# Respacing the pieces of the next tile's front behind the expert gathers of a transformer block

## The chip, the cores and the metric

One core of a Trainium2 chip runs the whole program. The metric is the time of one execution on the device in microseconds (us); lower is better. Engines are named as the profile names them: PE is the matrix engine (PEld its weight loads), DVE the vector engine, ACT the scalar engine, POOL the GpSimd engine, SP the sync engine, which only issues DMAs.

## The reference

The block takes 512 tokens of width 1024. Its first half is a pooling mixer beside an indexed sparse attention, its second half a product-key expert layer. All of it is float32.

```python
D_MODEL, SEQ, PEER_HEADS, PEER_KEYS, PEER_TOPK = 1024, 512, 8, 128, 16
h = rms_norm(x, norm1_g[l]) * (1 + sc1) + sh1
u, q, k, v, qi, ki, wi = jnp.split(h @ w_in[l], IN_SPLITS, axis=-1)
...  # pool_mixer(u); sparse_attention: top 128 keys by an indexer, softmax over them, per head
x = x + g1 * (jnp.concatenate([pool_out, attn_out], axis=-1) @ w_out[l])
h2 = rms_norm(x, norm2_g[l]) * (1 + sc2) + sh2
# peer_ffn(h2): per token and head
q = (xb @ wq).reshape(PEER_BLOCK, PEER_HEADS, 2, half)
s = jnp.einsum('thpd,hpnd->thpn', q, sub_keys)
s1, i1 = lax.top_k(s[:, :, 0], PEER_TOPK); s2, i2 = lax.top_k(s[:, :, 1], PEER_TOPK)
top_s, pos = lax.top_k(cand, PEER_TOPK)   # of the sums s1 + s2
ug = u_tab[eid]; a = gelu(jnp.einsum('td,thkd->thk', xb, ug))
vg = v_tab[eid]; y = jnp.einsum('thk,thkd->td', g * a, vg)
x = x + g2 * y
```

Each token picks 8 x 16 = 128 experts, and each expert is a row of u and a row of v, 8 KB together. For 512 tokens that is 537 MB of gathered rows.

## The kernel before, in words

The tokens lie in four tiles of 128 (tile 0 to tile 3). The program first makes the projections of all tiles, then the **front** of tile 0 alone: attention, output projection, second norm and the choice of experts. Then it runs the expert layer in 512 **slots** s, one per token, 128 to a tile. A slot is one indirect DMA of 1 MB issued by POOL (L540, 128 rows of 8 KB, one per expert, into one of NB = 7 buffers `ring`), then one product on DVE against the token's row (L1419, 1024 wide, with its sum in `dots`), a Gelu (L1039) and a scaled copy into `lhs` (L1048) on ACT, and four matmuls on PE (L833) which add the 128 weighted v rows into `acc`. When PE is done with a buffer it tells POOL (`v_used`), and POOL issues the gather that is 7 slots on. Twice in four slots PE also spreads half a token row into `H` (L817, `make_row`) and ACT copies it to `hrow` (L1031, `copy_row`), from which DVE's next products read.

Behind these slots the front of the next tile is made: tile 1's behind the slots of tile 0, and so on; behind tile 3's slots there is none. A front is cut into PIECES = 71 pieces. Every engine runs its program in order, and on each of them `front_piece(j, n)` stands right behind the work of the slot that a table gives to piece n; the slot is the same on PE, ACT and DVE. Semaphores join the parts of a piece. In the groups below, names such as END+4 mean piece 39 + 4:

- IDX (pieces 0 to 9): indexer scores, and TOP (10 to 26): 16 rounds of `max` and `match_replace` on DVE (L1250, L1251) that find the 128 keys. W, the number of keys, is 256, 384 and 512 for tiles 1, 2 and 3.
- ATT (27 to 38): eight heads in pairs. An odd piece has DVE add the bias (L1263) and ACT take the exponentials of two heads (L958); an even one has PE transpose them (L702) and ACT copy them out (L967). The Exp and the Gelu of the slots use different tables of ACT, so each pair costs two table loads. Products with the values (L710) follow.
- END (39 to 49): DVE normalises the attention (END, L1272 to L1279), PE turns it (L717) and multiplies with w_out (END+4, END+5, L727), DVE adds and norms (END+6, END+7), PE and DVE turn and modulate (END+8 to END+10, L734, L1305, L743).
- PEER (50 to 70): 16 pieces with 16 matmul instructions each in the trace (8 products in float32) for the expert queries (L767), and on DVE four groups g of four pieces from PEER+5 on: `top_of_blocks` (the 16 best of four score blocks), nothing, `top_sums`, and `pick` (the expert numbers). The last pick makes the list that the next tile's gathers read.

The table is WEIGHT. Piece n stands at the slot that the sum of the weights before it gives:

```python
for n in range(PIECES):
    s_at = SLOTS * (j - 1) + 1 + (SLOTS - 12) * sum(WEIGHT[:n]) // sum(WEIGHT)
```

So a piece's weight is the distance to the piece after it, and only ratios count. A front always lies in slots 1 to 114 or so of the tile.

Of the kernel before, what the change touches and what calls it, by code (L numbers as in the profile page):

```python
# [54 lines left out]
IDX, TOP, ATT, END, PEER, PIECES = 0, 10, 27, 39, 50, 71  # L55
# [1 line left out]
OUT_PROJ = (END + 4, END + 5)  # L57
BEHIND_FIRST = {END + 1: (("pool", 0),), X2: (("qi", 0),), PEER + 4: (("qi", 1),), PEER + 8: (("pool", 1),),
                PEER + 12: (("qi", 2),), PEER + 16: (("qi", 3), ("pool", 2), ("pool", 3))}
WEIGHT = [5] * TOP + [8] * (ATT - TOP) + [10] * (END - ATT) + [14] * (PEER - END) + [16] * (PIECES - PEER)  # L60


def constants():
# [21 lines left out]
def hymba_block(nc, x, c, ada_w, ada_b, norm1_g, w_in, pool_w, pool_scale, pool_out_g, q_norm_g,  # L85
# [5 lines left out]
    with ExitStack() as ctx:  # L91
# [299 lines left out]
        for j in range(1, NT):  # L391
            for n in range(PIECES):
                s_at = SLOTS * (j - 1) + 1 + (SLOTS - 12) * sum(WEIGHT[:n]) // sum(WEIGHT)
                behind.setdefault(s_at, []).append((j, n))
# [1064 lines left out]
```

## Time and profile before

| | |
|---|---|
| median of 3 runs | 1640.58 us (1640.07 to 1646.21) |
| the profiled execution: its own time | 1642.21 us |
| its span, first to last instruction | 1640.3 us |
| gathers: number, bytes | 512, 536.90 MB |
| DVE busy, share of the span | 1086.0 us, 66% |
| PE busy, share of the span | 1183.6 us, 72% |
| ACT busy, share of the span | 537.6 us, 33% |
| mean granted clock of PE | 0.856 |

The span is what the records cover; 1.9 us of the execution lie outside it. A busy share is a mean over the span, in which the first 300 us are the projections and the rest the slots.

### The profile page before, as it was taken

The numbers are of one execution on the slowest core, as the hardware profiler recorded it, in microseconds if no ns is written. First come the engines' busy times: TensorE is split into PE (matmuls) and PEld (weight loads), VectorE is DVE, ScalarE is ACT, GpSimd is POOL, SyncE is SP. The second block draws the span as 40 slices with busy tenths as digits, with TensorE's granted clock in tenths as the row PEclk, the third lists the DMA queues.
The fourth block names the chain that finished last, engine by engine and source line by source line (L and its number), as shares of the span: only waits on it lengthen the run. The fifth ranks groups of instructions, "written<-read, shape, count | busy, mean of one in ns | idle before, by whom it ended". The sixth has DMA issues, their size and how long they took to land.

```text
span 1640.3 us, 24411 instructions
## 1 busy us (share of the span) xinstructions
PE 1183.6 (72%) x8629; PEld 449.4 (27%) x8629; DVE 1086.0 (66%) x2834; ACT 537.6 (33%) x1547; POOL 660.1 (40%) x520
## 2 busy tenths in 40 slices
PE   4999889576768867667687766677876656666664
PEld 2454467111225421112244211132443111111110
DVE  4777439386666996866669969765599754545454
ACT  3121110234523233345332333363323333333332
POOL 0000000354544345544444455445544555555553
PEclk9999899887899987878999878799999777768777
DMA  8965510799999999999999999999999999999997
GB/s 356 410 253 196 205 42 26 285 387 421 385 421 420 421 413 413 421 421 368 422 420 415 406 411 421 421 350 423 421 415 411 395 421 421 421 422 421 420 422 306
DMA packets 89904, 608.88 MB, mean 371 GB/s; under 512 B 11432, under 2 KB 15736, under 8 KB 20664
## 3 DMA queue, kind: packets, MB, share of 16 engines
q0 software_dynamic: 73728, 536.90, 79.6%
q1 hardware_dynamic: 12728, 63.34, 9.9%
q10 hardware_dynamic: 3328, 7.08, 1.1%
q8 instruction: 70, 1.15, 0.3%
q14 instruction: 50, 0.41, 0.1%
HBM read 600.60 MB, written 6.55 MB: 370 GB/s over the span
## 4 chain that ended last, share of the span: by engine, by line
DMA 40%; PE 31%; DVE 13%; issue 7%; ACT 6%; POOL 2%; SPq 0%; DVEq 0%; ACTq 0%; POOLq 0%
DMA ring<-in_peer_uv,eidT 38%; PE A L626 7%; PE acc L833 7%; PE H L817 6%; DVE ring L1419 4%; PE B L767 3%; PE acc L795 2%; POOL ring L540 2%; DMA ring<-in_ada_w 2%; ACT lhs L1048 1%; DMA tile_in<-spill 1%; PE A L727 1%; ACT gel L1039 1%; PE acc L777 1%; ACT L1039 1%
## 5 line engine op out<-in xcount | busy, mean ns | idle before, releaser
L540 POOL DMA_INDIRECT ring<-in_peer_uv,eidT x512 | 650.2, 1270 | 669.3 <-PE acc L833 638.3
L1419 DVE SCALAR_TENSOR_TENSOR ring<-ring,hrow 128x1024 f32<-128x1024 f32 x512 | 618.2, 1223 | 352.7 <-DMA ring<-in_peer_uv,eidT 248.6
L833 PE MATMUL acc<-ring,lhs 128*32 128x256 f32 x4096 | 386.6, 461 | 397.1 <-ACT lhs L1048 389.7
L817 PE MATMUL H<-front,cst 32*32 32x512 f32 x2048 | 342.8, 746 | 6.0 <-ACT hrow L1031 2.1
L833 PEld LDWEIGHTS acc<-ring,lhs 128*32 128x32 f32 x4096 | 88.8, 117 | 804.8 <-ACT lhs L1048 734.7
L1039 ACT ACTIVATE gel<-dots 128x1 f32<-128x1 f32 x512 | 102.7, 201 | 577.3 <-DVE ring L1419 575.2
L1031 ACT ACTIVATE hrow<-H 128x512 f32<-128x512 f32 x256 | 151.6, 592 | 165.6 <-PE H L817 163.4
L1048 ACT ACTIVATE lhs<-gmask,gel 128x4 f32<-128x4 f32 x512 | 154.1, 301 | 20.8 <-PE acc L833 2.7
L767 PE MATMUL B<-tile_in,wq_sb 128*128 128x128 f32 x1024 | 134.4, 289 | 0.0
L767 PEld LDWEIGHTS B<-tile_in,wq_sb 128*128 128x128 f32 x1024 | 125.6, 201 | 19.2 <-issue 18.7
L519 POOL TENSOR_TENSOR front<-front,ring 128x1024 f32<-128x1024 f32 x2 | 4.7, 2344 | 210.2 <-ACT front L1019 210.2
L817 PEld LDWEIGHTS H<-front,cst 32*32 32x32 f32 x2048 | 43.2, 115 | 144.1 <-issue 69.4
L626 PE MATMUL A<-front,ring 128*128 128x512 f32 x128 | 56.4, 594 | 0.0
L1263 DVE CUSTOM_DVE_ANT_0 lg<-shared,A 128x128 f32<-128x128 f32 (+3 forms) x32 | 15.6, 488 | 42.7 <-issue 25.6
L1419 DVE DVE_READ_ACCUMULATOR ring<-ring,hrow 128x1 f32 x512 | 42.3, 83 | 0.0
L519 POOL TENSOR_TENSOR ring<-front,ring 128x1024 f32<-128x1024 f32 x2 | 5.0, 2518 | 79.6 <-ACT front L1019 79.6
L727 PE MATMUL A<-wout_sb,prT 128*128 128x512 f32 x64 | 32.1, 651 | 1.3 <-ACT prT L974 1.3
L626 PEld LDWEIGHTS A<-front,ring 128*128 128x128 f32 x128 | 23.8, 190 | 27.3 <-issue 27.3
L626 PE MATMUL A<-kv,ring 128*128 128x512 f32 x64 | 29.6, 623 | 1.2 <-DVE ring L1139 1.2
L626 PE MATMUL A<-ring 128*128 128x512 f32 x64 | 28.1, 592 | 0.0
L675 PE MATMUL A<-kidxT,tile_in 64*128 64x256 f32 (+2 forms) x48 | 18.0, 593 | 13.4 <-DMA tile_in<-spill 13.4
L998 ACT ACTIVATE prT<-B 128x512 f32<-128x512 f32 x16 | 9.6, 597 | 53.3 <-PE B L767 53.3
(198 smaller groups left out, 1037.7 us busy)
## 6 DMA issues: line engine op xcount, KB each, us to landing
ring<-in_ada_w SPq DMA_DIRECT2D x6, 2048.0 KB, 14.6
wq_sb<-in_ada_w SPq DMA_DIRECT2D x5, 2048.0 KB, 11.6
wq_sb<-in_peer_wq SPq DMA_DIRECT2D x4, 2048.0 KB, 14.6
ring<-in_peer_uv,eidT POOLq DMA_INDIRECT x512, 13.7
front<-in_w_in SPq DMA_DIRECT2D x2, 2048.0 KB, 15.1
ring<-in_w_in SPq DMA_DIRECT2D x2, 2048.0 KB, 14.3
shared<-in_sub_t ACTq DMA_DIRECT2D x4, 1024.0 KB, 9.3
wq_sb<-in_x SPq DMA_DIRECT2D x4, 512.0 KB, 6.0
```

What stands on the lines that cost most here:

```text
L540: pool.indirect_dma_start(uvbuf[t % NB], None, peer_uv[0], bass.IndirectOffsetOnAxis(ap=eidT[:, j % 2, at:at + 1], axis=0),).then_inc(uv_l ...
L626: last = mm(o, mine, every, start=(k == 0), stop=(k == KT - 1))
L675: mm(A[i % 2][:, 0:W], qiT[o:o + HD, (i // 2) * P:(i // 2 + 1) * P], kidxT[o:o + HD, 0:W], start=True, stop=True).then_inc(dotted, 1)
L727: last = mm(A[half][:, :], attT[:, k * P:(k + 1) * P], wout_sb[:, k, half * 512:(half + 1) * 512], start=(k == 0), stop=(k == 3))
L767: last = mm(B[:, b * P:(b + 1) * P], wq_sb[:, g, k, b * P:(b + 1) * P], h2T[:, k * P:(k + 1) * P], start=(k == 0), stop=(k == KT - 1))
L795: last = mm(acc[half][:, :], plT[j % 2][:, k * P:(k + 1) * P], w_top[k // 2][:, k % 2, cut], start=(k == 0), stop=(k == 3))
L817: last = mm(H[rows, :], ident[rows, at:at + 1].broadcast_to([32, 32]), front[rows, 1 + j % 2, half * 512:(half + 1) * 512], start=True, st ...
L833: last = mm(acc[k % 2][32 * c4:32 * c4 + 32, 0:256], lhs[:, g % 2, n % 8, :], vbuf[s % NB][:, 256 * c4:256 * c4 + 256], start=(s % 32 == 0 ...
L1031: fn(hrow[:, n % 2, half * 512:(half + 1) * 512], H[:, :], ACT.Copy).then_inc(h_copied, 1)
L1039: fn(gel[:, at:at + 1], dots[:, at:at + 1], ACT.Gelu).then_inc(gelu_done, 1)
L1048: fn(lhs[:, g % 2, r8, r8:32:8], gmask[:, 32 * g + token_of(n % 32), :], ACT.Copy, scale=gel[:, at:at + 1]).then_inc(lhs_ready, 1)
L1419: v.scalar_tensor_tensor(out=buf, in0=buf, scalar=1.0, in1=hrow[:, n % 2, :], op0=ALU.mult, op1=ALU.mult, accum_out=dots[:, s % DB:s % DB ...
```

## The change

Only the table of weights changes. Its sum goes from 796 to 1155, so weights are to be read as shares of their sum.

```diff
-WEIGHT = [5] * TOP + [8] * (ATT - TOP) + [10] * (END - ATT) + [14] * (PEER - END) + [16] * (PIECES - PEER)
+WEIGHT = [7] * TOP + [10] * (ATT - TOP) + [17] * (END - ATT) + [13] * (PEER - END) + [12] * 5 + [53, 10, 30, 34] * 4
```

By the formula above the pieces stand at these slots of the tile:

| pieces | before | now |
|---|---|---|
| TOP (first, last) | 8, 26 | 8, 24 |
| ATT+1, +3, +5, +7 (the Exp pieces) | 29, 32, 35, 38 | 26, 30, 33, 37 |
| ATT+2, +4, +6, +8 | 31, 33, 36, 39 | 28, 31, 35, 38 |
| END (DVE's normalisation) | 45 | 45 |
| END+4, END+5 (w_out) | 53, 55 | 50, 52 |
| END+6, +7, +8, +9, +10 | 57, 59, 61, 63, 65 | 53, 54, 56, 57, 58 |
| PEER to PEER+4 | 68, 70, 72, 75, 77 | 59, 61, 62, 63, 64 |
| top_of_blocks, g = 0 to 3 | 79, 89, 98, 107 | 65, 78, 91, 104 |
| top_sums | 84, 93, 103, 112 | 72, 85, 97, 110 |
| pick | 86, 96, 105, 114 | 75, 88, 100, 113 |

ACT, the attention of tile 1 behind the slots of tile 0, between the third and the fourth pair's Exp. L1039 with L1048 is one slot. Before:

```order
L1039 ACT_TABLE_LOAD
L1039 ACTIVATE gel<-dots 128x1
L1048 ACTIVATE lhs<-gmask,gel 128x4
L1031 ACTIVATE hrow<-H 128x512
L967 ACTIVATE prT<-T 128x256 x2
L1039 ACTIVATE gel<-dots 128x1
L1048 ACTIVATE lhs<-gmask,gel 128x4
L1031 ACTIVATE hrow<-H 128x512
L1039 ACTIVATE gel<-dots 128x1
L1048 ACTIVATE lhs<-gmask,gel 128x4
L958 ACT_TABLE_LOAD
```

The same place now:

```order
L1039 ACTIVATE gel<-dots 128x1
L1048 ACTIVATE lhs<-gmask,gel 128x4
L1039 ACTIVATE gel<-dots 128x1
L1048 ACTIVATE lhs<-gmask,gel 128x4
L967 ACTIVATE prT<-T 128x256 x2
L1039 ACTIVATE gel<-dots 128x1
L1048 ACTIVATE lhs<-gmask,gel 128x4
L1031 ACTIVATE hrow<-H 128x512
L1039 ACTIVATE gel<-dots 128x1
L1048 ACTIVATE lhs<-gmask,gel 128x4
L1031 ACTIVATE hrow<-H 128x512
L958 ACT_TABLE_LOAD
```

Four slots instead of three stand between the two Exp pieces, and two instead of one ahead of the copies of the transposed heads.

DVE, expert choice of tile 1 behind the slots of tile 0, from the end of `top_of_blocks` of group 1 to `pick`. Before:

```order
L1334 CAST topf<-topi 128x64
L1419 SCALAR_TENSOR_TENSOR ring,dots<-ring,hrow 128x1024 x4
L1341 TENSOR_TENSOR lg<-topv 128x2x64
L1344 TENSOR_TENSOR lg<-topv 128x2x48
L1323 MAX cval<-lg 128x8 x2
```

The same place now:

```order
L1334 CAST topf<-topi 128x64
L1419 SCALAR_TENSOR_TENSOR ring,dots<-ring,hrow 128x1024 x7
L1341 TENSOR_TENSOR lg<-topv 128x2x64
L1344 TENSOR_TENSOR lg<-topv 128x2x48
L1323 MAX cval<-lg 128x8 x2
```

Seven products of slots stand where four stood.

PE, second norm and first expert query of tile 1 behind the slots of tile 0, from the first turn (L734) on. Before:

```order
L734 MATMUL T<-cst,front 128x128 x8
L833 MATMUL acc<-ring,lhs 32x256 x8
L841 MATMUL acc<-front,cst 32x256 x4
L817 MATMUL H<-front,cst 32x512 x4
L833 MATMUL acc<-ring,lhs 32x256 x4
L817 MATMUL H<-front,cst 32x512 x4
L833 MATMUL acc<-ring,lhs 32x256 x4
L743 MATMUL T<-cst,tile_in 128x128 x8
L833 MATMUL acc<-ring,lhs 32x256 x8
L817 MATMUL H<-front,cst 32x512 x4
L833 MATMUL acc<-ring,lhs 32x256 x4
L767 MATMUL B<-tile_in,wq_sb 128x128 x8
```

The same place now:

```order
L734 MATMUL T<-cst,front 128x128 x8
L817 MATMUL H<-front,cst 32x512 x4
L833 MATMUL acc<-ring,lhs 32x256 x8
L743 MATMUL T<-cst,tile_in 128x128 x8
L833 MATMUL acc<-ring,lhs 32x256 x4
L767 MATMUL B<-tile_in,wq_sb 128x128 x8
```

Four slots' matmuls (L833, x4 to a slot) stood between the two turns and three between the second turn and the query; now it is two and one. SP and POOL have the same rows in the same order in both programs.

## Rows read from the trace of the kernel before

**Rows 1.** The page: what the DMA engines moved, in 40 slices of 41 us.

```profile
GB/s 356 410 253 196 205 42 26 285 387 421 385 421 420 421 413 413 421 421 368 422 420 415 406 411 421 421 350 423 421 415 411 395 421 421 421 422 421 420 422 306
```

**Rows 2.** Stretches; columns: us, PE, PEld, DVE, ACT, POOL busy; PEclk, DMA share, GB/s.

```profile
383.50:443.50 60.00, 42.76 (x340) 14.31 (x344) 36.15 (x81) 33.40 (x87) 25.82 (x22) 0.80 0.99 396
...
530.00:640.00 110.00, 78.52 (x714) 31.59 (x712) 97.50 (x308) 36.95 (x114) 50.06 (x44) 0.88 1.01 415
714.90:774.90 60.00, 43.87 (x352) 16.61 (x352) 36.20 (x80) 34.28 (x85) 23.99 (x21) 0.84 0.98 384
...
860.00:970.00 110.00, 79.22 (x712) 33.63 (x712) 97.06 (x307) 35.86 (x112) 51.99 (x45) 0.88 1.01 409
1048.60:1108.60 60.00, 44.04 (x364) 18.82 (x360) 35.76 (x77) 35.47 (x84) 23.46 (x20) 0.90 0.96 372
1108.60:1190.00 81.40, 62.30 (x523) 25.65 (x520) 47.43 (x105) 26.60 (x85) 41.75 (x33) 0.92 1.01 422
1190.00:1300.00 110.00, 78.42 (x728) 33.97 (x726) 99.85 (x324) 36.86 (x114) 48.11 (x43) 0.89 1.00 406
1312.00:1610.00 298.00, 189.86 (x1464) 33.56 (x1464) 149.26 (x246) 93.42 (x296) 166.07 (x119) 0.75 1.01 421
```

**Rows 3.** Gathers from issue to landing: at 1075 to 1108.6, then at 1312 to 1610.

```profile
DMA to landing us min/median/max: 6.1/8.2/12.0
...
DMA to landing us min/median/max: 13.2/14.5/16.0
```

**Rows 4.** ACT in order of time, tile 3's attention: its four Exp table loads.

```profile
1055.24 1.28 ACT L958 ACT_TABLE_LOAD   x1
...
1066.85 1.28 ACT L958 ACT_TABLE_LOAD   x1
...
1073.95 1.09 ACT L967 ACTIVATE prT<-T 128x512 f32<-128x512 f32 x2 [1.96 <-PE T L702]
...
1075.90 1.28 ACT L958 ACT_TABLE_LOAD   x1
...
1085.43 1.28 ACT L958 ACT_TABLE_LOAD   x1
```

**Rows 5.** All engines at 1100 to 1101: one slot's matmuls, one half row.

```profile
1100.60 0.64 PE L833 MATMUL acc<-ring,lhs 128*32 128x256 f32 x8
...
1101.38 1.06 PE L817 MATMUL H<-front,cst 32*32 32x512 f32 x8
```

**Rows 6.** DVE in order of time, tile 1's expert choice: where its pieces begin and end.

```profile
561.28 0.18 DVE L1362 TENSOR_SCALAR cbits<-cpos 128x32 uint32<-128x32 uint32 x1
...
566.42 1.22 DVE L1419 SCALAR_TENSOR_TENSOR ring<-ring,hrow 128x1024 f32<-128x1024 f32 x1
...
567.57 1.22 DVE L1419 SCALAR_TENSOR_TENSOR ring<-ring,hrow 128x1024 f32<-128x1024 f32 x1
...
568.71 0.89 DVE L1323 MAX8 topv<-A 128x8 f32<-128x128 f32 x4
...
573.68 1.22 DVE L1419 SCALAR_TENSOR_TENSOR ring<-ring,hrow 128x1024 f32<-128x1024 f32 x1
...
580.20 0.29 DVE L1341 TENSOR_TENSOR lg<-topv 128x128 f32<-128x128 f32 x1
...
583.15 1.21 DVE L1419 SCALAR_TENSOR_TENSOR ring<-ring,hrow 128x1024 f32<-128x1024 f32 x1
```

**Rows 7.** DVE, groups by form: the key search at W = 512.

```profile
L1250 DVE MAX8 small<-shared 128x8 f32<-128x512 f32 x16 | 11.1, 691 | 0.0
L1251 DVE MATCH_REPLACE8 shared<-small,shared 128x512 f32<-128x512 f32 x16 | 10.8, 676 | 0.0
...
L1251 DVE MATCH_VALUE_LOAD shared<-small,shared 128x8 f32 x48 | 4.4, 92 | 1.6
```

**Rows 8.** The chain that ended last: query pieces of 16 matmuls, full and half clock.

```profile
236.04 1.79 PE B L767 x16
...
492.61 3.71 PE B L767 x16
```

## The prediction

> **What bounds the kernel now.** I read the page's slices first: from the tenth slice on the DMA engines move 411 to 423 GB/s nearly everywhere, and the exceptions (385, 368, 350, and 406, 395) come at the same places of each tile [rows 1]. The stretches say which places. Behind the last tile no front is made, and 119 gathers take 298.0 us at 421 GB/s, so a slot costs 298.0/119 = 2.50 us when nothing else holds it up [rows 2]. That is the floor of a slot, and the kernel is bound by the gathers wherever it is reached. The change moves no byte and takes no instruction away. It can only win what the gathers lose now, or lose more.
>
> What they lose is (421 - rate)/421 of a stretch [rows 2]. In the 60 us from slot 28 of a tile on (the attention): 396, 384 and 372 GB/s behind tiles 0, 1 and 2, so 3.6, 5.3 and 7.0 us, together 15.9 us. In the 110 us of the expert choice (slots 81 to 124 or so): 415, 409 and 406, so 1.6, 3.1 and 3.9 us, together 8.6 us. In the middle stretch behind tile 2 the rate is 422: nothing is lost there. The start of tile 0 loses some too (285 and 387 in slices 8 and 9 [rows 1]); the IDX pieces stand where they stood, so that stays. The pot is 15.9 + 8.6 = 24.5 us.
>
> A gather isn't late as soon as an engine is. There are 7 buffers. In the last tile a gather takes 14.5 us from issue to landing, mostly in the queue behind the others; where the rate is low it is 8.2, at the least 6.1 us [rows 3]. So the engines may fall about 14.5 - 8.2 = 6.3 us behind before the DMA engines run short. After that each further us of delay is lost.
>
> **Attention, from slot 25 to 45.** Here it is a chain, not one full engine: DVE adds the bias, ACT loads the Exp table, makes two heads, loads the Gelu table, does a slot, PE does its matmuls and turns the heads, ACT waits for that (1.96 us at one such place), copies them out, and only then does the next slots. Behind tile 2 the four Exp loads start at 1055.24, 1066.85, 1075.90 and 1085.43 [rows 4]. Each pair had 3 slots, 3 x 2.50 = 7.5 us, and took 11.6, 9.05 and 9.53 us: 4.1 + 1.6 + 2.0 = 7.7 us behind after three pairs, and the fourth pair and the 5 us block of END follow.
>
> The change gives the pairs 4, 3 and 4 slots and puts 8 instead of 7 between the last one and END. The attention's own work is the same; three more slots lie in it. A slot brings 2.50 us of gather time and costs the engines 0.64 us of its own matmuls and half of 1.06 us of a half row (two in four slots) on PE, 1.17 us [rows 5], and 1.15 us on DVE (566.42 to 567.57 [rows 6]). So each added slot gives back 2.50 - 1.17 = 1.3 us, three give 3.9 us. No tile can win more than it loses: 3.6 + 3.9 + 3.9 = 11.4 us is the upper bound. Against it stand two things. Those three slots come from the key search, which now has a piece behind every slot from 8 to 24. For the last front (W = 512) DVE then needs 0.69 + 0.68 us and 0.09 for a load of values [rows 7] and 1.15 for the slot, 2.61 against 2.50: 17 x 0.11 = 1.9 us behind on entering ATT. And the loss is spread over a closed ring: when the delay shrinks, part of the gain only refills the 6.3 us. If half does, it is 5 us, the lower bound. I take 8 us.
>
> **Expert choice, from slot 65 on.** Here it is DVE alone. `top_of_blocks` lasts from 568.71 to 573.68 = 4.97 us, `top_sums` from 580.20 to 583.15 = 2.95, `pick` from 561.28 to 566.42 = 5.14 [rows 6]: 13.1 us for a group, 52.2 for four. Before, they stood in slots 79 to 114, 35 slots = 87.5 us. The slots' own products take 35 x 1.15 = 40.3 us, so DVE had 92.5 us of work in 87.5: it falls behind by 5 us or more, which the slack nearly covers, and what isn't covered is the 8.6 us in three tiles. DVE was busy 97.06 and 99.85 us of 110 in these stretches, which go beyond the pieces [rows 2]. Now they stand in slots 65 to 113: 48 slots = 120 us, with 52.2 + 55.2 = 107.4 us of work. Within a group the gaps are 7, 3 and 3 slots. One slot gives back 2.50 - 1.15 = 1.35 us: 7 slots cover the 4.97, 3 cover the 2.95 (4.05), and the 5.14 of a pick leaves 1.1 us, so the worst is 1.1 + 4.97 = 6.1 us behind, just inside the slack of 6.3. I leave 2 us of the 8.6 lost in all and count 6.6 gained (bounds 4 and 8.6).
>
> **The middle, from slot 45 to 64.** This pays for both. What stood in slots 45 to 77 now stands in 45 to 64. Behind tile 2, PE was busy 62.3 us of the 81.4 from 1108.6 on, 77%, for END+2 to PEER+5 or so in some 32 slots [rows 2]. The same pieces now get about 17 slots, 42.5 us, and the load of the sub-keys (`skT`, 128 x 2048 floats, 1 MB, as much as a gather) adds some 2.5 us: 45 us. Taking out 15 slots of 1.4 us (1.17 at full clock, more at half) and one query piece of 1.8 us [rows 8] leaves 62.3 - 21 - 1.8 = 39.5 us: 88%. PE can do that, but it catches up hardly at all, and it comes here 6 us behind from the attention. Each of END+6 to END+10 also hands over between ACT, DVE and PE with one slot or two in between. The lower bound is no cost: busy stays under the stretch. For the upper one I let PE's catching up fail by 3 us a tile, 9 us: 39.5 us at a third more would be 52, or 7 us over 45, of which the slack takes half. I take 4.5 us, the middle, since neither end is nearer to a row.
>
> **The sum.** -8 - 6.6 + 4.5 = -10.1 us. Against the profiled execution's own 1642.2 us that gives 1632.1. The median of the runs is 1.6 us lower (1640.6), so I predict 1630.5 us. The parts' bounds are -11.4 - 8.6 + 0 = -20 and -5 - 4 + 9 = 0: 1620.6 to 1640.6. As not all reach their ends together, the likeliest case's own range is 1622 to 1637.
>
> **The rivals.** A measurement here can tell about 0.5%, 8.2 us, from no change.
>
> *The loss only moves (38%).* The gathers already run at 421 GB/s for all but 24.5 us of some 1300. What attention and choice give back, the squeezed middle takes: with 9 us there, and the closed ring keeping half of the attention's share, it is -5 - 6 + 9 = -2 us, 1638.6, and 1633.6 with a middle of 4 us. For it: PE at 88% right behind the worst place of the tile. Against it: DVE's 5 us overload in the choice is plain arithmetic, and it goes.
> The Trainium skill ("Perfetto Trace Analysis", Identifying Performance Opportunities) says that improving a kernel generally means improving its most-contended engine, here the DMA engines, which this change leaves alone; by that alone it would be no change. The same section tells the reader to find the gaps on that engine, and the rates of the stretches are those gaps.
>
> *The middle becomes PE-bound (12%).* PE's granted clock is 1.2 or 2.4 GHz; in the middle stretch behind tile 2 it was at full speed most of the time (0.92) and behind the last tile less (0.75) [rows 2]. A query piece costs 1.79 us at full speed and 3.71 at half [rows 8]. If PE, waiting at the hand-overs, gets the half clock in slots 50 to 64, its work grows by a half, from 39.5 to 59 us in 45. Less the slack of 6.3 that is 8 us a tile, 24 in all against 14.6 gained: +9, 1650 us. It decides when the clock of that stretch falls below about 0.75: there the work is 39.5 x 0.92/0.75 = 48.5 us, over the 45.
> The Trainium skill ("TensorE: Matmul & The Clock Gate", What's actually happening) has it that the throttled state is the default and activity releases it. By it the denser middle keeps the full clock, which speaks against this rival, while the sparser choice would fall to the half one. The trace agrees: busiest stretches, highest clock. That the choice's PE work then takes longer is harmless as the last tile shows: clock 0.75 and still 421 GB/s [rows 2].
>
> *The forecast (50%).* It asks that DVE was the limit in the choice and slots the cure in the attention.
>
> **How the numbers follow.** Forecast 50%: 1622 to 1637, mostly under 1632.4, where faster by 0.5% begins. Moved loss 38%: 1633 to 1642. PE-bound 12%: 1642 to 1655. I leave out below 1621 and above 1643, some 2 in 10 together. Faster by over 0.5%: 45% of the first case and 5% of the second, 0.50; slower by over 0.5% (above 1648.8): 0.08; the rest, 0.42, within.
>
> **What would show it.** In the profile after: the expert choice's stretch of each tile at 418 GB/s or more with DVE busy about 90% and no run of it at 99%; attention stretches at 400, 392 and 385 or so; Exp loads of a 4-slot pair 10 to 10.7 us apart, those of the 3-slot pair 8.3 to 9; the stretch of slots 48 to 65 below 421 for the first time, with PE at 85 to 90%. I am wrong if the middle loses more than 3 us a tile, or if the Exp loads keep their distance per slot, that is if an added slot gives nothing back.

## The result: slower by 1.2%, and where the time went

The changed kernel takes 1663.53 us (median of 4 runs, 1660.85 to 1665.83). The kernel before, run beside it, takes 1643.29 us (4 runs, 1640.07 to 1646.21). The ratio is 1.0117 with an interval of [1.0091, 1.0143]: slower, on the other side of what was forecast. The profiled execution after took 1662.79 us for a span of 1660.9, so 20.6 us more than the one before (1642.21).

The slices of 41 us on the page of the changed kernel, as [rows 1] of before:

```profile
GB/s 357 411 239 212 184 42 29 310 380 407 361 409 384 420 421 421 421 406 321 420 383 420 420 420 421 417 319 414 380 421 421 416 421 421 421 421 421 421 421 310
```

Each tile's front now shows two dips where there was one: 361, 321 and 319 GB/s in its attention, and 384, 383 and 380 two slices later. Behind the second dip nearly every slice is at 420 or 421.

The stretches of the changed kernel, columns as in [rows 2] (us, PE, PEld, DVE, ACT, POOL busy; PEclk, DMA share, GB/s). For each tile in turn: 60 us from slot 28 or so (attention), then the 41 to 45 us up to slot 64 by the landings (left out for tile 1), the 33 us behind that, and the 110 us of the expert choice:

```profile
386.30:446.30 60.00, 43.03 (x320) 14.72 (x324) 34.27 (x74) 29.86 (x81) 23.55 (x20) 0.73 0.96 369
446.30:487.00 40.70, 31.62 (x228) 11.25 (x220) 23.23 (x53) 12.87 (x39) 15.33 (x14) 0.89 1.01 422
487.00:520.00 33.00, 29.96 (x276) 17.16 (x272) 23.38 (x83) 10.42 (x35) 14.16 (x12) 0.95 0.94 359
533.00:643.00 110.00, 78.02 (x660) 26.06 (x664) 88.99 (x251) 37.86 (x117) 51.42 (x44) 0.81 1.01 421
724.50:784.50 60.00, 44.31 (x324) 17.48 (x324) 30.89 (x68) 30.11 (x75) 23.07 (x19) 0.76 0.91 343
...
829.00:862.00 33.00, 29.37 (x289) 17.23 (x289) 23.71 (x85) 10.31 (x33) 14.75 (x14) 1.00 0.95 371
875.00:985.00 110.00, 77.57 (x664) 26.00 (x664) 88.59 (x250) 37.74 (x119) 51.88 (x45) 0.83 1.01 421
1065.50:1125.50 60.00, 43.94 (x348) 18.76 (x348) 31.27 (x68) 31.95 (x77) 21.92 (x19) 0.82 0.91 344
1125.50:1170.00 44.50, 34.12 (x247) 11.99 (x248) 27.72 (x60) 14.99 (x47) 19.35 (x16) 0.86 1.00 413
1170.00:1203.00 33.00, 29.38 (x289) 17.24 (x288) 24.60 (x85) 10.61 (x35) 14.76 (x13) 1.00 0.96 377
1216.00:1326.00 110.00, 77.10 (x672) 25.52 (x672) 88.40 (x251) 37.77 (x118) 53.81 (x45) 0.84 1.01 419
1333.00:1631.00 298.00, 186.67 (x1464) 33.19 (x1456) 149.62 (x246) 92.84 (x296) 166.02 (x118) 0.77 1.01 421
```

With the prediction's measure, (421 - rate)/421 of a stretch:

| stretch, three tiles together | before [rows 2] | after |
|---|---|---|
| attention, 60 us each | 15.9 us lost | 7.4 + 11.1 + 11.0 = 29.5 |
| 33 us behind slot 64 or so | none seen | 4.9 + 3.9 + 3.4 = 12.2 |
| expert choice, 110 us each | 8.6 | 0.5 |

That is +13.6, +12.2 and -8.1, +17.7 us of the 20.6. The rest is mostly the first 28 slots of tile 0, where the landings of the gathers show 11.5 us lost against 9.2 before; the first slots of the other tiles lose the same in both. The last stretch is as it was (421 GB/s). So one part did what it was to do, and two parts did harm.

The four Exp table loads behind tile 2 in the changed kernel, as [rows 4]:

```profile
1063.04 1.28 ACT L958 ACT_TABLE_LOAD   x1 [0.76 <-DVE small L1263]
...
1076.62 1.28 ACT L958 ACT_TABLE_LOAD   x1
...
1088.08 1.28 ACT L958 ACT_TABLE_LOAD   x1
...
1101.00 1.28 ACT L958 ACT_TABLE_LOAD   x1
```

They stand 13.6, 11.5 and 12.9 us apart, for 4, 3 and 4 slots. Before it was 11.6, 9.05 and 9.53 for 3 slots each: 38.0 us over 11 slots against 30.2 over 9. Two added slots took 7.8 us where the gathers need 5.0. In these two executions they gave nothing back; they lost 2.8.

### The profile page after: what moved, and what is told of

The parts are those of the page before. It is cut to its first block, busy times and chain, and to the rows that moved or that the text cites. A ratio compares the mean times of both kernels' runs of the same rounds, so it can differ in the third digit from the quotient of the medians.

```text
span 1660.9 us, 24411 instructions
## 1 busy us (share of the span) xinstructions
PE 1198.9 (72%) x8629; PEld 449.8 (27%) x8629; DVE 1086.5 (65%) x2834; ACT 538.1 (32%) x1547; POOL 655.2 (39%) x520
## 4 chain that ended last, share of the span: by engine, by line
DMA 36%; PE 35%; DVE 14%; issue 7%; ACT 6%; POOL 1%; SPq 0%; DVEq 0%; ACTq 0%; POOLq 0%
DMA ring<-in_peer_uv,eidT 33%; PE acc L833 8%; PE H L817 7%; PE A L626 7%; DVE ring L1419 4%; PE B L767 4%; PE acc L795 2%; PE A L727 2%; DMA ring<-in_ada_w 1%; ACT lhs L1048 1%; DMA tile_in<-spill 1%; ACT gel L1039 1%; POOL ring L540 1%; PE acc L777 1%; ACT L1039 1%
## 5 line engine op out<-in xcount | busy, mean ns | idle before, releaser
L833 PE MATMUL acc<-ring,lhs 128*32 128x256 f32 x4096 | 397.9, 472 | 403.0 <-ACT lhs L1048 398.8
L817 PE MATMUL H<-front,cst 32*32 32x512 f32 x2048 | 349.8, 760 | 5.0 <-ACT hrow L1031 2.2
L833 PEld LDWEIGHTS acc<-ring,lhs 128*32 128x32 f32 x4096 | 89.0, 119 | 822.6 <-ACT lhs L1048 722.3
L1039 ACT ACTIVATE gel<-dots 128x1 f32<-128x1 f32 x512 | 102.6, 200 | 536.9 <-DVE ring L1419 533.4
L1031 ACT ACTIVATE hrow<-H 128x512 f32<-128x512 f32 x256 | 151.8, 593 | 217.3 <-PE H L817 216.6
L1048 ACT ACTIVATE lhs<-gmask,gel 128x4 f32<-128x4 f32 x512 | 154.1, 301 | 18.3 <-DVE gmask L1394 1.4
L767 PE MATMUL B<-tile_in,wq_sb 128*128 128x128 f32 x1024 | 129.9, 282 | 0.0
L767 PEld LDWEIGHTS B<-tile_in,wq_sb 128*128 128x128 f32 x1024 | 121.4, 195 | 18.2 <-issue 17.7
L1323 DVE MAX8 topv<-A 128x8 f32<-128x128 f32 x64 | 14.2, 284 | 36.1 <-PE A L757 36.1
L626 PE MATMUL A<-kv,ring 128*128 128x512 f32 x64 | 29.5, 620 | 1.2 <-DVE ring L1139 1.2
## 6 DMA issues: line engine op xcount, KB each, us to landing
wq_sb<-in_ada_w SPq DMA_DIRECT2D x5, 2048.0 KB, 11.6
wq_sb<-in_peer_wq SPq DMA_DIRECT2D x4, 2048.0 KB, 14.8
```

Source lines behind the costliest of these rows:

```text
L626: last = mm(o, mine, every, start=(k == 0), stop=(k == KT - 1))
L767: last = mm(B[:, b * P:(b + 1) * P], wq_sb[:, g, k, b * P:(b + 1) * P], h2T[:, k * P:(k + 1) * P], start=(k == 0), stop=(k == KT - 1))
L817: last = mm(H[rows, :], ident[rows, at:at + 1].broadcast_to([32, 32]), front[rows, 1 + j % 2, half * 512:(half + 1) * 512], start=True, st ...
L833: last = mm(acc[k % 2][32 * c4:32 * c4 + 32, 0:256], lhs[:, g % 2, n % 8, :], vbuf[s % NB][:, 256 * c4:256 * c4 + 256], start=(s % 32 == 0 ...
L1031: fn(hrow[:, n % 2, half * 512:(half + 1) * 512], H[:, :], ACT.Copy).then_inc(h_copied, 1)
L1039: fn(gel[:, at:at + 1], dots[:, at:at + 1], ACT.Gelu).then_inc(gelu_done, 1)
```

## The experiments

Three theories were to be tested. **Phase** (attention): each pair of heads needs ACT to be free of PE between the copies of one pair's turned heads (L967) and the exponentials of the next (L958); the slots now put half-row copies (L1031) between them. **Wait** (middle): DVE stands in front of `top_of_blocks` of group 0 until PE has made the scores (L757). **Backlog** (middle): PE has more work there than gather time, whoever waits for it. The rival to all was the forecast's own second rival, a fallen clock: in the attention stretches the granted clock fell from 0.80, 0.84 and 0.90 [rows 2] to 0.73, 0.76 and 0.82.

All kernels of this section replace the weights by a list of 71 slots. Rows in their profiles may therefore differ from the changed kernel's by their line numbers alone, +4 behind the list (L962 is Exp, L971 the copies, L1035 `hrow`, L1052 `lhs`, L1327 `topv`, L771 the queries).

```diff
-                s_at = SLOTS * (j - 1) + 1 + (SLOTS - 12) * sum(WEIGHT[:n]) // sum(WEIGHT)
+                s_at = SLOTS * (j - 1) + AT[n]
```

Times are medians beside the kernel before on the same chip. The ratio and its 95% interval are taken over all runs, and can differ from the quotient of the two medians by 0.1%. Losses by stage are worked out from the landings of the gathers in each kernel's one profiled execution, whose own time stands under "profiled": how much later than 2.50 us a slot (2.497, unrounded) they come, three tiles together (slots 28 to 50 for the attention, 64 to 80 behind the middle, 80 to 128 for the choice). The same measure gives before 16.8, 1.0 and 12.4 us and after 31.1, 13.6 and 4.3.

| kernel | median us | before us | ratio | interval | profiled | attention | 64-80 | choice |
|---|---|---|---|---|---|---|---|---|
| att_new_only | 1653.66 | 1645.2 | 1.0058 | 1.0034-1.0082 | 1658.02 | 30.7 | 1.1 | 11.6 |
| att_old_rest_new | 1654.25 | 1645.2 | 1.0045 | 1.0032-1.0058 | 1661.72 | 23.2 | 18.4 | 4.3 |
| choice_later | 1662.93 | 1645.2 | 1.0109 | 1.0078-1.0141 | 1659.61 | 29.7 | 11.7 | 3.8 |
| middle_even | 1638.03 | 1645.2 | 0.9955 | 0.9936-0.9974 | 1644.13 | 23.7 | 1.0 | 5.4 |
| exp_phase3 | 1631.36 | 1643.1 | 0.9931 | 0.9915-0.9948 | 1631.43 | 2.1 | 0.9 | 11.6 |
| exp_phase1 | 1644.39 | 1643.1 | 1.0017 | 1.0004-1.0030 | 1643.76 | 24.6 | 1.1 | 4.5 |
| queries_spaced | 1642.14 | 1643.1 | 0.9997 | 0.9981-1.0013 | 1646.07 | 21.8 | 4.7 | 4.3 |
| queries_dense | 1639.41 | 1643.1 | 0.9978 | 0.9966-0.9991 | 1635.83 | 18.1 | 0.9 | 5.7 |
| exp_phase2 | 1635.37 | 1641.32 | 0.9971 | 0.9954-0.9988 | 1638.99 | 14.8 | 1.0 | 6.6 |
| changed_phase3 | 1638.70 | 1641.32 | 0.9983 | 0.9973-0.9993 | 1639.65 | 1.9 | 15.7 | 4.1 |
| before_phase3 | 1634.77 | 1641.32 | 0.9958 | 0.9942-0.9975 | 1634.93 | 2.7 | 1.1 | 15.7 |
| best | 1631.19 | 1641.32 | 0.9939 | 0.9922-0.9955 | 1631.53 | 2.4 | 1.2 | 11.7 |

The unchanged attention reads 16.8, 23.2, 23.7, 21.8 and 18.1 us in five kernels, so a single profile's attention loss is good to some 7 us in that placing. The profiled executions of `att_old_rest_new` and `middle_even` were the slowest of their kernels, 7.5 and 6.1 us over the median; those with 18.1 and 16.8 us lost were not.

### Halves of the change

`att_new_only` has the key search and the attention of the changed kernel and the rest of before:

```diff
+      + [25, 26, 28, 30, 31, 33, 35, 37, 38, 40, 42, 43]        # ATT, as changed
+      + [45, 47, 49, 51, 53, 55, 57, 59, 61, 63, 65]            # END, as before
```

> Pieces 0 to 38 (key search and attention) at the slots of the changed kernel, all pieces from END on at those of the kernel before. If the losses of the changed kernel are made where its gathers slow down, that is about 13 us in the attention, 3 in the first slots and 13 behind slot 65, this one has the first two and not the third: about 1657 us, 16 over the kernel before. Rival: the attention loses only because what follows it is denser; then this one is within 4 us of the kernel before.

Measured 1.0058: the attention's half alone costs some 9 us, with its loss at 30.7 us and none of the changed kernel's loss behind slot 64 (1.1, before 1.0).

`att_old_rest_new` is the other half:

```diff
+      + [28, 29, 31, 32, 33, 35, 36, 38, 39, 41, 42, 44]        # ATT, as before
+      + [45, 46, 48, 49, 50, 52, 53, 54, 56, 57, 58]            # END, as changed
+      + [59, 61, 62, 63, 64, 65, 71, 72, 75, 78, 84, 85, 88, 91, 96, 97, 100, 104, 109, 110, 113])
```

> The other half: pieces 0 to 38 at the slots of the kernel before, all from END on at those of the changed kernel. Local losses: it keeps the 13 us behind slot 65 and the some 8 us gained in the expert choice, about 1646 us, 5 over the kernel before, with DVE waiting 7 to 8 us for the scores ahead of the first top_of_blocks. Rival (the squeeze feeds back on the attention): 1655 or more.

Measured 1.0045, 7 to 9 us over before and so between what was expected and its rival, with 18.4 us lost in slots 64 to 80 where 13 were expected. The halves add: 0.58% and 0.45% make 1.03% beside the whole's 1.17%. Neither needs the other.

### The middle

`choice_later` is the changed kernel with `top_of_blocks` of group 0 at slot 70 instead of 65, so that nothing of DVE waits for the scores there:

```diff
-      + [59, 61, 62, 63, 64, 65, 71, 72, 75, 78, 84, 85, 88, 91, 96, 97, 100, 104, 109, 110, 113])
+      + [59, 61, 62, 63, 64, 70, 74, 75, 78, 81, 87, 88, 91, 94, 99, 100, 103, 106, 110, 111, 113])
```

> The changed kernel with the expert choice alone moved: top_of_blocks of group 0 at slot 70 instead of 65, six slots behind the scores' piece instead of one, and the groups 11, 12 and 12 slots apart. Theory: the loss behind slot 65 is DVE standing in front of scores that PE, 8 us late, has not made. Then the wait falls from 7.9 us to under 2, slots 64 to 76 lose under 3 us in three tiles instead of 13, and the time is about 1651 us, 12 under the changed kernel. Rival: PE's backlog from the squeezed middle is the loss by itself, whoever waits for it; then the gathers slow down at the same slots, and the time stays at 1660 or more.

It tells Wait from Backlog. DVE's waits at 825 to 850 us in the changed kernel (what waited <- for whom: us in total, times, longest):

```profile
DVE topv L1323 <- PE A L757: 7.9, 1, 7.9
DVE ring L1419 <- ACT hrow L1031: 2.6, 1, 2.6
```

The same stretch in `choice_later`:

```profile
DVE ring L1423 <- ACT hrow L1035: 8.5, 2, 6.0
DVE ring L1423 <- DMA ring<-in_peer_uv,eidT: 2.1, 2, 1.2
```

The wait for the scores is gone and others have taken its place, 10.6 us in all as against 10.5: the products wait for the token's half rows, which PE spreads and ACT copies. The time stayed, 1662.93 us. The Wait theory fell. DVE was only the first to meet a late PE.

PE itself, in order of time, from the matmuls of tile 1's slot 59 and the first query behind them, in the changed kernel:

```profile
822.37 0.64 PE L833 MATMUL acc<-ring,lhs 128*32 128x256 f32 x8
822.94 2.05 PE L767 MATMUL B<-tile_in,wq_sb 128*128 128x128 f32 x16
824.92 1.06 PE L817 MATMUL H<-front,cst 32*32 32x512 f32 x8
825.91 0.64 PE L833 MATMUL acc<-ring,lhs 128*32 128x256 f32 x8
826.70 1.06 PE L817 MATMUL H<-front,cst 32*32 32x512 f32 x8
...
837.57 1.16 PE L757 MATMUL A<-shared,prT 128*128 128x128 f32 x8
838.57 1.95 PE L767 MATMUL B<-tile_in,wq_sb 128*128 128x128 f32 x16
...
842.00 2.05 PE L767 MATMUL B<-tile_in,wq_sb 128*128 128x128 f32 x16
```

And the same kernel's busy times, first from the end of slot 48's matmuls to the end of the last query above, then from the third row to that end (columns as above):

```profile
790.70:844.10 53.40, 44.52 (x356) 22.00 (x354) 29.40 (x87) 15.71 (x48) 21.54 (x18) 0.94 1.00 409
...
824.90:844.10 19.20, 18.84 (x177) 12.09 (x176) 8.66 (x40) 4.95 (x15) 7.20 (x7) 1.00 0.97 383
```

PE is busy 18.84 of 19.20 us at full clock, and 83% of the whole stretch. The sum says why: pieces PEER to PEER+5 bring six query pieces into slots 59 to 65, 7 slots and 17.5 us of gather time. They are 6 x 2.05 = 12.3, the scores 1.16, seven slots' matmuls 7 x 0.64 = 4.5, four half rows 4.2 and one move of the result 0.6: 22.8 us. As each row starts a little before the one ahead of it ends, the trace has them in 21.7 us, from 822.37 to 844.05.

`middle_even` keeps the attention of before, spreads END and the queries over slots 45 to 71, and the choice over 74 to 113:

```diff
+      + [45, 46, 48, 49, 52, 54, 56, 58, 59, 61, 62]            # END
+      + [64, 66, 67, 69, 71, 74, 78, 79, 81, 84, 88, 89, 92, 95, 99, 100, 103, 106, 110, 111, 113])
```

> Attention at the slots of the kernel before, the pieces from END+3 to PEER+4 in slots 49 to 71, top_of_blocks of group 0 at slot 74 and the groups 10, 11 and 11 slots apart (before 10, 9, 9). If both losses are local and the gain in the choice is real, nothing is left but the gain: about 1636 us, 7 under the kernel before. If the choice gains only by having 48 slots, it is within 3 us of the kernel before.

Measured 0.9955: 7.2 us faster than before. In its 820 to 860 us, which hold the query pieces, the gathers are not held up:

```profile
820.00:860.00 40.00, 32.89 (x304) 17.98 (x301) 27.36 (x85) 12.69 (x41) 16.64 (x16) 0.96 1.01 421
```

In the same 40 us of `choice_later`:

```profile
820.00:860.00 40.00, 35.24 (x348) 20.02 (x344) 26.68 (x85) 12.89 (x43) 21.88 (x18) 1.00 0.97 386
```

Two kernels ask whether END's squeeze or the close queries are to blame. `queries_spaced` has END as changed and the queries at 60, 63, 65, 68, 70; `queries_dense` has END spread as in `middle_even` and the queries at 64 to 68; from PEER+5 on both are `middle_even`. END and PEER to PEER+4 of each:

```diff
+      + [45, 46, 48, 49, 50, 52, 53, 54, 56, 57, 58] + [60, 63, 65, 68, 70]    # queries_spaced
+      + [45, 46, 48, 49, 52, 54, 56, 58, 59, 61, 62] + [64, 65, 66, 67, 68]    # queries_dense
```

> Attention at the slots of the kernel before; END+1 to END+10 at those of the changed kernel (46 to 58); only the five query pieces PEER to PEER+4 are spread, at 60, 63, 65, 68 and 70, and the choice is that of middle_even. Theory: what is lost behind slot 64 is made by the six query pieces that stand in seven slots, 2.05 us each on top of each slot's own 1.2. Then slots 64 to 80 lose under 3 us in three tiles instead of 13, and the time is that of middle_even within 3 us, near 1638. Rival (the closely set turns and hand-overs of 50 to 58 leave PE late): 6 us or more are lost there, near 1645.

> The other half of that test: all as in middle_even, END+1 to END+10 spread over 46 to 62, but the five query pieces in five slots, 64 to 68. Theory (density of the queries alone): 5 x 2.05 + 1.2 + 5 x 1.2 = 17 us of PE in 12.5 us, less than the slack when PE is not late beforehand, so 1 to 3 us lost in three tiles and about 1640 us. Rival (any such density is fatal): 8 us or more lost there, 1646 or more.

The squeezed END alone loses 4.7 us behind slot 64, which is between what was expected (under 3) and its rival (6 or more), the close queries alone 0.9, both together 13.6 as changed and 11.7 to 18.4 in the other kernels that have both. The close queries need 5 x 2.05 + 5 x 0.64 + 3 x 1.06 = 16.6 us in 12.5, 4.1 too many, which the slack of the buffers covers if PE comes to them on time. Only when the squeezed END has used that slack up is the excess lost. The traces bear this out. From a gather's landing to the issue of the gather that takes its buffer, `queries_dense` needs some 5 us at slot 64, just ahead of the queries, and at most 8 behind them. With the squeezed END and spaced queries (`queries_spaced`) it is 11 to 12 us at slot 58 and falls from slot 62 on. In the changed kernel it is some 11 at slot 58 and 15 to 17 at slot 66. A buffer's round of 7 slots is 17.5 us, and a gather takes 6.1 us at the least from its issue to its landing [rows 3]. By these two numbers a delay over some 11.4 us is lost (an estimate).

### The attention

`exp_phase3`, `exp_phase2` and `exp_phase1` all take the changed key search and `middle_even` behind slot 45. Four slots lie between all their Exp pieces. Only the phase differs. Half rows are spread and copied in slots whose number leaves 0 or 1 when divided by 4:

```diff
+      + [25, 27, 29, 31, 33, 35, 37, 39, 41, 42, 43, 44]        # phase 3: Exp at 27, 31, 35, 39
+      + [24, 26, 28, 30, 32, 34, 36, 38, 40, 41, 42, 44]        # phase 2: Exp at 26, 30, 34, 38
+      + [24, 25, 27, 29, 31, 33, 35, 37, 39, 40, 42, 44]        # phase 1: Exp at 25, 29, 33, 37
```

Between an even piece's copies and the next Exp, ACT then has 0, 1 or 2 half rows to copy. The changed kernel has 1, 2 and 2 between its pairs, the kernel before 1, 0 and 1.

> From END on as in middle_even; key search in slots 8 to 24 as in the changed kernel; in the attention each pair gets 4 slots, the Exp pieces at 27, 31, 35 and 39, the pieces that turn heads at 29, 33, 37 and 41. No half row is copied between the copies of the turned heads and the next Exp. Theory (phase): what an Exp piece costs is set by what ACT must first wait for from PE. Here it waits for nothing, so the Exp loads are 10.0 to 10.7 us apart and slots 28 to 50 lose under 12 us in three tiles, instead of 24 in middle_even and 31 in the changed kernel: about 1627 us, 11 under middle_even. Rival (a slot more between pairs costs more than it brings, wherever it lies): 12 us or more apart as in the changed kernel, and 1648 us or more.

> The same kernel with the pairs at the other phase, again 4 slots each: Exp pieces at 25, 29, 33 and 37, the turning pieces at 27, 31, 35 and 39. Ahead of each Exp, ACT has to copy both half rows, each behind PE. Theory (phase): Exp loads 12.0 to 13.0 us apart, slots 28 to 50 lose 30 us or more in three tiles, and the time is 15 us or more over exp_phase3, near 1648. Rival: the distance and the time are those of exp_phase3 within 4 us, since both have 12 slots for the same work.

> Between exp_phase3 and exp_phase1, all else as in both: Exp pieces at 26, 30, 34 and 38, the turning pieces at 28, 32, 36 and 40. Between the copies of the turned heads and the next Exp, ACT copies one half row, where it copied none in exp_phase3 and two in exp_phase1. Theory (each half row in that gap costs a wait for PE): the time lies between the two, 1634 to 1641 us, with 6 to 18 us lost in slots 28 to 50 of three tiles (2.1 and 24.6 in the others) and Exp loads 10.5 to 11.8 us apart. Rival (something else than the half rows separates the two, such as the region's end behind slot 31): within 2 us of one of them.

Measured: 0.9931, 0.9971 and 1.0017 for 0, 1 and 2 half rows, with attention losses of 2.1, 14.8 and 24.6 us. For phase 1 more was expected, 1648 us and 30 or more lost. That is a dose and its response, with the same work, the same spacing of the pairs and the same rest; only the last few pieces of ATT differ in their distances. (Each ratio is to the kernel before as it ran beside that kernel: 1643.1 us for phases 1 and 3, 1641.32 for phase 2.)

Three things limit what this shows. First, when the pieces shift, the two half rows only change sides: between an Exp and the copies of the turned heads that follow it there are 2, 1 and 0. That the gap behind the copies is the one that counts is read from the rows below. Second, the distances of the Exp loads order the phases less clearly than the times do: 10.5, 10.4 and 11.1 us on the mean behind tiles 0, 1 and 2 in phase 3, 11.7, 13.2 and 12.6 in phase 2 (expected were 10.5 to 11.8), 11.9, 12.8 and 13.8 in phase 1. Third, the granted clock differs too. It doesn't make the order by itself: behind tiles 0 and 1 phase 1 lost more than phase 2 (3.7 and 8.1 us against 1.8 and 7.3) at a higher clock (0.83 and 0.82 against 0.79 and 0.80, slots 28 to 50). Which share of each loss is the clock's was not taken apart.

ACT in order of time behind tile 1 in `exp_phase3`, from the copies of the turned heads on (start, us, engine, line, operation, [idle before <- releaser]):

```profile
722.67 0.87 ACT L971 ACTIVATE prT<-T 128x384 f32<-128x384 f32 x2 [1.35 <-PE T L706]
723.43 0.20 ACT L1043 ACTIVATE gel<-dots 128x1 f32<-128x1 f32 x1
...
724.14 0.30 ACT L1052 ACTIVATE lhs<-gmask,gel 128x4 f32<-128x4 f32 x1
724.46 1.28 ACT L962 ACT_TABLE_LOAD   x1
...
727.08 1.28 ACT L1043 ACT_TABLE_LOAD   x1
...
735.41 1.28 ACT L962 ACT_TABLE_LOAD   x1 [1.04 <-DVE small L1267]
```

The same place in `exp_phase1`:

```profile
733.63 0.87 ACT L971 ACTIVATE prT<-T 128x384 f32<-128x384 f32 x2 [3.92 <-PE T L706]
...
734.92 0.60 ACT L1035 ACTIVATE hrow<-H 128x512 f32<-128x512 f32 x1
...
736.72 0.60 ACT L1035 ACTIVATE hrow<-H 128x512 f32<-128x512 f32 x1 [0.78 <-PE H L821]
737.34 1.28 ACT L962 ACT_TABLE_LOAD   x1
...
739.96 1.28 ACT L1043 ACT_TABLE_LOAD   x1
...
749.59 1.28 ACT L962 ACT_TABLE_LOAD   x1
```

Without half rows ACT goes from the copies through two slots' Gelu to the Exp load in 1.8 us and waits for nobody, so PE still has those slots' matmuls and the products with the values to do while ACT makes exponentials. With two of them ACT takes 3.7 us and waits for the last half row, that is until PE has nearly caught up. Then ACT takes 4 us for two loads and the exponentials, and PE, whose next matmuls need `lhs`, stands. PE in `exp_phase3` beside that Exp, with work from 724.02 to 728.04 and an idle time of 0.97 us behind it:

```profile
724.02 1.11 PE L837 MATMUL acc<-ring,lhs 128*32 128x256 f32 x16 [1.14 <-ACT lhs L1052]
...
726.98 1.06 PE L821 MATMUL H<-front,cst 32*32 32x512 f32 x8
729.01 0.64 PE L837 MATMUL acc<-ring,lhs 128*32 128x256 f32 x8 [0.97 <-issue]
```

PE in `exp_phase1`, idle for 3.13 us while ACT is at the Exp of 737.34:

```profile
741.84 1.34 PE L837 MATMUL acc<-ring,lhs 128*32 128x256 f32 x16 [3.13 <-ACT lhs L1052]
```

The Exp loads shown are 11.0 us apart in the first (the widest of that tile; the others are 9.9 and 10.2) and 12.3 in the second, where four slots of gathers take 10.0. The stretch of 50 us from just ahead of tile 1's first Exp in `exp_phase3`:

```profile
713.50:763.50 50.00, 34.77 (x324) 14.04 (x324) 30.76 (x67) 32.80 (x80) 21.67 (x20) 0.95 1.01 420
```

and in `exp_phase1`:

```profile
710.50:760.50 50.00, 35.58 (x273) 15.22 (x269) 25.92 (x52) 30.77 (x72) 18.99 (x16) 0.80 0.95 370
```

PE's clock (0.95 against 0.80) goes with it: in the slower kernel part of PE's work runs at the lower level.

### Do the parts stand alone

`changed_phase3` is the changed kernel with the attention of `exp_phase3`, `before_phase3` the kernel before with the changed key search and that attention:

```diff
+      + [25, 27, 29, 31, 33, 35, 37, 39, 41, 42, 43, 44]        # ATT in both; the rest as changed, or as before
```

> The changed kernel with its attention alone moved to the slots of exp_phase3; END to the last pick stand where the change put them. Theory: the attention's loss of 31 us in three tiles goes to some 3; the loss behind slot 64 stays in part, since the query pieces still stand close, but PE comes to END less late: 5 to 13 us there. About 1636 us. Rival (what the attention gives back is lost again behind slot 45): 1650 or more.

> The kernel before with its key search and attention moved to the slots of exp_phase3, all from END on unmoved: what the attention's place is worth by itself. 17 to 23 us are lost there in the kernel before; with some 3 left: about 1629 us, 14 under it. Rival (the gain of exp_phase3 over the kernel before needs its spaced choice): 1637 or more.

With the attention cured the changed kernel still loses 15.7 us behind slot 64 (5 to 13 were expected), so the middle's loss is not carried over from the attention. Eleven slot numbers take it from 1.0117 to 0.9983. On the kernel before, with the changed key search, that attention gives 0.9958: 6.5 us by the medians, where 14 were expected and the loss in the attention fell by 14.

### A version that beats both

`best` has that attention, one or two slots between the pieces of the middle, and `top_of_blocks` behind a gap of three to five slots:

```diff
+      + [25, 27, 29, 31, 33, 35, 37, 39, 41, 42, 43, 44]
+      + [45, 46, 48, 49, 51, 53, 55, 57, 58, 60, 61]
+      + [62, 63, 65, 66, 67, 70, 74, 75, 77, 82, 87, 88, 90, 94, 99, 100, 102, 106, 110, 111, 113])
```

> Attention as in exp_phase3; END+1 to END+10 at 46 to 61, queries at 62 to 67, top_of_blocks at 70, 82, 94 and 106, so that the choice has 44 slots. Where all three losses are local: 2 us in the attention, 1 to 3 behind slot 64, 4 in the choice, against 2, 1 and 11.6 in exp_phase3: about 1627 us.

Measured 1631.19 us, 0.9939 [0.9922, 0.9955]; `exp_phase3` had 1631.36 and 0.9931. The two are alike within their intervals, and both beat before and after. Both were expected at 1627 us. What is missing shows in the choice, where they lose 11.7 and 11.6 us. `exp_phase3` and `middle_even` have the same slots from 45 on, and the second loses 5.4 there. Behind tiles 0, 1 and 2, DVE starts slot 64's product 1.8, 4.5 and 4.3 us after the gather has landed in `exp_phase3`, and 1.5, 1.6 and 1.9 us after it in `middle_even`; the choice then loses 2.4, 5.2 and 4.0 us against 1.7, 2.5 and 1.1. So where the attention loses nothing, the engines come to the choice later behind the gathers, and part of what was won is lost there. `changed_phase3`, which loses in the middle, loses only 4.1 in the choice. That the carried delay is the cause was not tried by itself.

## Why the prediction was wrong, step by step

The forecast was 1630.5 us, within 1621 to 1643; measured were 1663.5. The terms were to sum to -10.1 us, and the profiled executions differ by +20.6. Two terms failed: the attention's by its sign, the middle's by its size.

- **The floor of a slot and the pot held.** The last tile is still at 421 GB/s, and what was won or lost shows as rates of stretches.
- **Attention: "each added slot gives back 2.50 - 1.17 = 1.3 us" failed, by its sign.** The term was -8 us, and measured were +13.6 between the two profiled executions and some +9 by the medians of `att_new_only`. It counted a slot's own work on PE and took the gap for idle time to be filled. But the added slots shifted which slots lie between a pair's hand-overs, and with 2 half rows there instead of 0 or 1 ACT and PE take turns instead of working side by side. The loads should have stood 10 to 10.7 us apart for 4 slots and 8.3 to 9 for 3, and behind tile 2 stood 13.6, 12.9 and 11.5. The trace of before had a sign of it, which was averaged away. Its pair of 11.6 us begins behind a half row for which ACT had waited 1.82 us, and its copies then wait 4.52 us for PE; the next pair's copies wait 1.96 [rows 4]. That half rows are the cause rests on three phases with nearly everything else held and on ACT's rows. Moving the half rows themselves wasn't tried, and the clock's share in it stays open. The two rows meant, ACT behind tile 2 in the kernel before:

```profile
1054.62 0.60 ACT L1031 ACTIVATE hrow<-H 128x512 f32<-128x512 f32 x1 [1.82 <-PE H L817]
...
1064.84 1.09 ACT L967 ACTIVATE prT<-T 128x512 f32<-128x512 f32 x2 [4.52 <-PE T L702]
```

- **Expert choice: right in the changed kernel.** 6.6 us were counted (bounds 4 and 8.6) and 8.1 measured. The rates are 421, 421 and 419. DVE is busy 88 to 89 of 110 us, 80 to 81% and not the 90% that was given: that was worked out for slots 65 to 113, and the stretch goes beyond them. `middle_even` shows the gain as time: -7.2 us with the attention of before. That "part of the gain only refills" the slack, which the prediction said of the attention, is what `exp_phase3` and `best` show later, in the choice.
- **The middle: mis-sized.** +4.5 us was taken, upper bound 9, measured +12.2. The step that failed is "39.5 us: 88%. PE can do that". As a mean over 17 slots it came near (83%, 44.5 of 53.4 us behind tile 1), but six query pieces lie in the last seven slots, 22.8 us of work in 17.5. A mean over the stretch hid the peak. The bound "loses more than 3 us a tile" for being wrong was passed (4.1).
- **The rival of a PE-bound middle** had the place but not the cause. It was to be decided by a clock below 0.75. The clock was 0.95, 1.00 and 1.00 behind slot 64, and 0.94 over slots 49 to 65 behind tile 1; PE was full at full speed, as the work alone was too much. The Trainium skill ("TensorE: Matmul & The Clock Gate", What's actually happening) has it that activity releases the throttle. The trace agrees, with 1.00 in the fullest stretch. That was a reason against the rival's condition and none against its result. In the choice the clock fell from 0.88 or 0.89 to 0.81 to 0.84, and the gathers kept their 421 GB/s.
- **The rival of the moved loss** (38%) had the direction of the middle's loss, but no loss in the attention.
- **The chance of slower, 0.08,** was too small for another reason: both lower bounds of the gains stopped at a gain. Nothing excluded a loss in the attention.

The Trainium skill ("Perfetto Trace Analysis", Identifying Performance Opportunities) tells the reader to look for the gaps on the engine of interest and to find what each one waits for. Followed in that way, pair by pair, the attention's gaps lead to ACT's copies and PE's turns: the copies waited 3.92 us in the rows of `exp_phase1` and 1.35 in those of `exp_phase3`.

## What to carry to other kernels

When work is moved among the steps of a chain that several in-order engines share, write out for one period what stands between each hand-over on every engine, and count the operations that themselves wait for the other side; a placement with the right spacing and the wrong phase can cost more than it frees. Check the fullest run of pieces against the time of just those slots, not the mean of the stretch. And where only a mean speaks for a gain, let its lower bound be a loss. Last, a delay that is cured in one stage can show up again in the next.

## What the runs showed of the hardware

The same attention placing lost between 17 and 24 us in five kernels, while `exp_phase3`, in which ACT and PE don't take turns, had all of its four times within 1 us (1631.28 to 1632.26). The spread goes with PE's granted clock: behind tile 1 (slots 28 to 50) the five lost 5.6, 7.5, 10.3, 11.3 and 12.0 us at a clock of 0.84, 0.81, 0.74, 0.72 and 0.72. Which of the two leads, the waits or the clock, is not shown. What a level costs is in [rows 8]: a query piece took 1.79 us at full and 3.71 at half clock.

A switch of ACT's table showed no more than its load. In the changed kernel, behind tile 1:

```profile
758.90 1.28 ACT L958 ACT_TABLE_LOAD   x1
760.19 0.61 ACT L958 ACTIVATE shared<-lg,small 128x384 f32<-128x384 f32 x1
...
761.51 1.28 ACT L1039 ACT_TABLE_LOAD   x1
762.81 0.20 ACT L1039 ACTIVATE gel<-dots 128x1 f32<-128x1 f32 x1
```

The next ACTIVATE starts 1.29 and 1.30 us after the load did. The Trainium skill ("ScalarE: Activation LUTs", What ACT_TABLE_LOAD costs) adds a drain and comes to 2.66 us for a switch; here, where ACT was idle ahead of neither load for over 0.1 us, the measurement decides: 1.28 us.
